# TensorE's heads written out, the retention output's matmuls moved by one k-tile, one index product rectified earlier

### What is the reference?

```python
proj = rmsnorm(x, norm1_g) @ w_in            # 2048 columns in, all heads' parts out
# indexer: 16 heads of width 64
s = einsum('bqhd,bkd->bqhk', qi, ki)
score = einsum('bqhk,bqh->bqk', relu(s), wi) * IDX_HEAD_DIM ** -0.5
# retention of each of 8 heads, in chunks of 128 tokens
decay = where(diff >= 0, exp(max(diff, 0) * lg), 0)
inner = einsum('bhij,bjhe->bihe', einsum('bihd,bjhd->bhij', q, k) * decay, v)
cross = einsum('bihd,bhde->bihe', q, R) * exp((i + 1) * lg)
R_new = exp(n * lg) * R + einsum('bjhd,bjhe,jh->bhde', k, v, zeta)
rg = rmsnorm(ret_o) * silu(gr)
mixed = concatenate([attn_o, rg]) @ w_out
```

### Which lines change?

TensorE's loop over heads 1 to 7 is written out. `output_and_decay`, which TensorE did between the gate tile's two units, is done before that tile's k-tile 9, one k-tile into the second unit. On ScalarE, index product 39 is rectified before the four casts of the sample tokens' queries, not after them and the casts of two samples' keys.

```diff
@@ TensorE, head(i)
-                head_tile(3, between=output_and_decay)
+
+                def output_in_tile(k):
+                    if k == 9:
+                        output_and_decay()
+
+                head_tile(3, ready=output_in_tile)
                 pe.wait_ge(s_xd, e0 + taken(13))
...
-            head(0, first=True)
-            with pe.Fori(1, NH) as i:
-                head(i)
+            for i in range(NH):
+                head(i, first=i == 0)
@@ ScalarE
+            dot_rectified(39)
             act.wait_ge(s_evac, TILE_QA)
             for rows_ in (slice(0, ID), slice(ID, P)):
                 nc.scalar.copy(q4[rows_, :, :, 0], q_s[0:ID, :, :])
...
             for at_, what, n in SAMPLE_STEPS:
                 if what == TURN:
                     sample_keys_high(n)
-                elif what == DOT:
+                elif what == DOT and n > 39:
                     dot_rectified(n)
```

### What did one profiled run look like?

How to read it: one execution, slowest core, us unless ns; L and a number is a source line. 1 busy time by engine, 2 the same in 40 slices (tenths; PEclk the granted TensorE clock), 3 DMA queues, 4 the chain that set the end, 5 groups by cost and what they waited for, 6 DMA issues and landing times.

```text
span 2255.2 us, 45062 instructions
## 1 busy us (share of the span) xinstructions
PE 2218.2 (98%) x17914; PEld 2180.1 (97%) x17914; DVE 1545.4 (69%) x2062; ACT 1025.2 (45%) x1310; POOL 1053.7 (47%) x800
## 2 busy tenths in 40 slices
PE   8999999999999999999999999999999999999997
PEld 7999899999999999899999999999999999999997
DVE  5789366666666644877777777777767667666687
ACT  5452232222223332566666666666434443344454
POOL 3534233333334744544455445544555454554553
PEclk9999999999999999999999999999999999999998
DMA  7535144433343456266776667767866666755632
GB/s 234 148 87 148 52 99 99 95 94 96 96 98 98 126 148 182 82 189 188 201 208 195 193 187 203 211 190 241 278 231 212 208 200 210 236 194 179 203 112 86
DMA packets 460429, 368.62 MB, mean 163 GB/s; under 512 B 20370, under 2 KB 422994, under 8 KB 459986
## 3 DMA queue, kind: packets, MB, share of 16 engines
q1 hardware_dynamic: 448850, 346.85, 52.4%
q10 hardware_dynamic: 11408, 19.38, 2.9%
HBM read 287.80 MB, written 77.80 MB: 162 GB/s over the span
## 4 chain that ended last, share of the span: by engine, by line
PE 89%; DVE 5%; DMA 2%; issue 2%; ACT 1%; POOL 0%; SPq 0%; ACTq 0%; DVEq 0%; POOLq 0%
PE psum L784 59%; PE psum L747 28%; DMA w_raw<-in_w_in_dram 2%; PE psum L781 1%; DMA x_in<-in_x_prompt_dram 0%; DVE rk L1770 0%; DVE psum L2166 0%; POOL w_lo L675 0%; ACT w_hi L1544 0%; DVE xr L1792 0%; DVE ndiag L2419 0%; DVE w_lo L2173 0%; DVE x_lo L2238 0%; DVE rq L1775 0%; DVE rk L1776 0%
## 5 line engine op out<-in xcount | busy, mean ns | idle before, releaser
L708 POOL TENSOR_TENSOR w_lo<-raw,w_hi 128x512 fp32r<-128x512 f32 x512 | 671.2, 1338 | 648.4 <-ACT w_hi L1544 642.5
L784 PE MATMUL psum<-bs,w_hi 128*128 128x260 f32 x3584 | 646.1, 283 | 2.2 <-DVE xr L2291 1.4
L675 POOL TENSOR_TENSOR w_lo<-w_raw,w_hi 128x512 fp32r<-128x512 f32 (+1 forms) x268 | 358.2, 1358 | 525.2 <-ACT w_hi L1292 521.0
L747 PE MATMUL psum<-a_hi,w_hi 128*128 128x260 f32 (+2 forms) x2016 | 587.6, 291 | 3.2 <-DVE a_lo L1802 3.0
L747 PE MATMUL psum<-a_hi,w_lo 128*128 128x260 f32 (+2 forms) x2016 | 577.5, 286 | 0.0
L747 PE MATMUL psum<-a_lo,w_hi 128*128 128x260 f32 (+2 forms) x2016 | 576.1, 286 | 0.0
L784 PEld LDWEIGHTS psum<-bs,w_hi 128*128 128x128 f32 x3584 | 552.2, 188 | 3.4 <-issue 3.1
L784 PE MATMUL psum<-bs,w_lo 128*128 128x260 f32 x1792 | 506.0, 282 | 0.0
L747 PEld LDWEIGHTS psum<-a_hi,w_hi 128*128 128x128 f32 (+1 forms) x2016 | 379.0, 188 | 10.5 <-issue 5.4
L747 PEld LDWEIGHTS psum<-a_lo,w_hi 128*128 128x128 f32 (+1 forms) x2016 | 378.7, 188 | 2.6 <-issue 1.9
L747 PEld LDWEIGHTS psum<-a_hi,w_lo 128*128 128x128 f32 (+1 forms) x2016 | 378.6, 188 | 0.0
(11 more groups left out here) (335 smaller groups left out, 3574.2 us busy)
## 6 DMA issues: line engine op xcount, KB each, us to landing
raw<-in_w_up_dram SPq DMA_DIRECT2D x128, 512.0 KB, 6.8
raw<-in_w_down_dram SPq DMA_DIRECT2D x128, 512.0 KB, 4.6
bs<-hidden_blocks SPq DMA_DIRECT2D x56, 1040.0 KB, 8.3
w_raw<-in_w_in_dram SPq DMA_DIRECT2D x100, 512.0 KB, 3.8
hidden_blocks<-hc_hi SPq DMA_DIRECT2D x32, 910.0 KB, 4.6
hidden_blocks<-hc_lo SPq DMA_DIRECT2D x32, 910.0 KB, 8.6
w_raw<-in_w_out_dram SPq DMA_DIRECT2D x32, 512.0 KB, 4.0
x_transposed<-xr ACTq DMA_DIRECT2D x2, 2080.0 KB, 7.4
```

The costliest lines, as they stand in the source:

```text
L675: last = nc.gpsimd.tensor_tensor(w_lo[:, slot, part, 0:cols], w_raw[:, raw, part, 0:cols], w_hi[:, slot, part, 0:cols].bitcast(F32), ALU.s ...
L708: last = nc.gpsimd.tensor_tensor(w_lo[:, ring(n), part, :], raw[:, b, part, :], w_hi[:, ring(n), part, :].bitcast(F32), ALU.subtract)
L747: last_mm = nc.tensor.matmul(out[:, half, :], w[:, slot, k, 0:cols], a[:, k0 + k, tokens], start=(first and k == 0 and part == 0), stop=(l ...
L784: return nc.tensor.matmul(out, lhsT, rhs, start=start, stop=stop, skip_group_check=True)
```

### How fast was the old version?

| what | value |
|---|---|
| median of three runs | 2258.41 us (2257.6 to 2259.28) |
| span of the profiled execution | 2255.2 us |
| TensorE matmuls (PE) busy | 2218.2 us, 98% |
| VectorE (DVE) busy | 1545.4 us, 69% |
| ScalarE (ACT) busy | 1025.2 us, 45% |
| GpSimd (POOL) busy | 1053.7 us, 47% |
| chain of waits, share of PE | 89% |

### What was expected?

The prediction took TensorE as the limit, its waits in the heads adding to the end. Terms: 2258.4 + 5 - 1.0 - 1.3 - 0.5 = 2260.6 us; it predicted 2260.5 us, 8 times in 10 between 2255 and 2265.

### Did it help?

The kernel needs nearly the same time, 0.16% more.

The changed kernel took 2261.67 us (median of 15 runs, 2260.45 to 2264.64) beside 2258.41 us for the kernel before (15 runs on the same chip): 1.0016 times the time before, with an interval of 1.0009 to 1.0024. That is 3.3 us slower by the medians. The profiled execution's span grew from 2255.2 to 2258.5 us.

The account below looks back on a forecast made before the run.

Parts of the forecast that it names:

- The size of the wait: TensorE's state update in each of eight heads: about 0.65 us of new waiting for VectorE's o_part, 5 us more in all.
- The rotated keys: Output's matmuls in the heads, moved behind one more k-tile: TensorE's wait for the rotated keys is hidden, 1.0 us less.
- Product 39: Index products, first query tile: 2.00 us wait before product 41 goes, product 42 waits for product 40's rectification; 1.3 us less.
- The written-out heads: TensorE's loop over heads: no stall to remove at boundaries, 0.5 us less for seven boundaries and cheaper waits.
- The way to the other side: State update in the heads: two chunks before o_part's already wait, so the 5 us are missing; about 2255.6 us; faster: 0.13.

### Why was the prediction right in its outcome, and where its terms were off?

The prediction gave 2260.5 us, a little slower and inside 0.2%; the kernel took 2261.67 us, 1.0016 times before. The main cause of the loss is the one it named: VectorE's chain from the output's matmuls to `o_part` no longer ends in time, and TensorE's state update, which needs the two banks that this chain occupies, waits for it in every head. TensorE waits 4.9 us in eight heads where it had waited 1.0 us in one, and the period of the middle heads grew from 57.83 to 58.50 us; over all eight heads 3.7 us were lost. With the output's move alone the kernel took 2263.93 us, 1.0023 times before (1.0013 to 1.0034); with the output put back into its old place and all else changed it took 2258.85 us, no different from before (0.9993 to 1.0011).

- **The size of the wait.** Predicted: six matmuls less to cover the chain, 0.65 us per head, 5 us in all. Measured: a weight load that idles 0.70 us in a middle head, and there a period longer by 0.67 us. The estimate rested on one reading of the trace before: eight weight loads, 0.119 us apart and the last 0.19 us long, should take 1.02 us, and their row had 1.04, with the fifth due just as `o_part` ended. There was no slack to use up. Taking this for every head was a little too much: in the last one TensorE had waited 1.0 us for the chain before the change, and now waits 1.4.
- **The rotated keys.** Predicted: 1.0 us of waits for them hidden. Measured: they are gone wherever the output stands inside the gate tile's second unit, and came back, 1.3 us, when it was put back between the units. The two heads that had these waits before hardly changed their periods, 58.45 and 58.61 us before and 58.49 and 58.50 after. This gain is real and smaller than what it cost: with the wait for `o_part` the prediction had 5 - 1.0 = 4.0 us lost in the heads, and 3.7 were measured.
- **Product 39.** Predicted: 1.3 us, since product 42 would come to wait for product 40. Measured: just that wait appeared, and 1.06 us were gained in place, slightly less. The gain is there in all three kernels in which product 39 was moved and in none of the others.
- **The written-out heads.** Predicted: 0.5 us less. This step failed. With the heads written out alone their period stayed at 57.82 us, so nothing was gained at the boundaries, and the four kernels with written-out heads have an extra gap of 0.7 to 0.9 us where the MLP's second half starts, because the hidden blocks that TensorE needs there land about 1 us later. Neither looped kernel has it. The term was +0.9 us in the trace of the changed kernel instead of -0.5, and nearly all that the forecast missed is here.
- **The way to the other side**, that the state update had been waiting already and the move only fills that time, held in part in the last head alone, where the wait of 1.0 us was there before; the eight weight loads of a middle head ran in one row.

Measured terms instead of predicted ones: 3.7 - 1.1 + 0.9 = 3.5 us; the medians give 3.3 us, and the interval 2.0 to 5.4.

### What carries over to other kernels?

Before matmuls are moved later to hide a wait for their inputs, look at who starts from their results and when that one's last result is needed: here 1.0 us of waiting for inputs was exchanged for waiting, in every head, for a chain of 9.8 us that had no slack, and 3.7 us were lost in all. The slack can be read off the trace as the distance between the chain's end and the instruction that needs it, found from the weight loads' even spacing, even where no idle time is listed. And before a loop on a busy engine is written out, look for a gap at its boundary: here the trace showed none, and nothing was gained.

### What did the runs show of the hardware that was not expected?

A wait of 2.15 us cost more than its length. With the output ahead of k-tile 11, the granted clock fell to 0.70 in the 4 us from 574 us, 0.88 in the next four, and was 1.00 again after that; the twenty matmuls behind the wait took 4.11 us in place of 2.62. It fell in the same way in all eight heads. The kernel before has such a fall too: behind a wait of 2.65 us for GpSimd, which ends at 949.60 us, the clock was 0.55 and 0.60 in the 2 us from 950 and from 952 us. The waits of 0.70 us (and one of 1.5 us in the last head) in the changed kernel left the clock at 1.00. So did the wait of 2.2 us of the kernel before in the first query tile, so the length of a wait alone doesn't say whether the clock falls; what makes the difference was not tried. The Trainium skill, "TensorE: Matmul & The Clock Gate", Part 1 (the HAM clock gate), gives 1.2 and 2.4 GHz as the two rates of TensorE. The trace agrees in size: eight weight loads took 1.78 us behind the wait and 0.97 us without it, 1.8 times as long.

Code that is written out in one place brought a stop in another: TensorE stood still for about 0.9 us some 850 us later, in instructions that the change didn't touch, because a transfer of hidden blocks landed 12.6 us after its issue in place of 11.5. The profile's row for the instruction queue has 142 packets in place of 120. In the four kernels with written-out heads one of these packets, 16 KB and 1.1 us long, starts 10 us ahead of the end of that stop, while these transfers are under way; in the two looped ones none starts in the 15 us ahead of the same matmul. That the packet delays the transfer was not shown.
